# Neighbourhood attention with the probabilities as the stationary operand

### Which function is being tuned?

```python
s_win = jnp.einsum('bjqhd,bjkhd->bhjqk', q_r, k_blk).astype(jnp.float32) * scale
s_win = jnp.where(mask, s_win + bias.astype(jnp.float32)[None], -jnp.inf)
s_ctx = jnp.einsum('bjqhd,bchd->bhjqc', q_r, k_c).astype(jnp.float32) * scale
p = jax.nn.softmax(jnp.concatenate([s_win, s_ctx], axis=-1), axis=-1).astype(v.dtype)
return (jnp.einsum('bhjqk,bjkhd->bjqhd', p[..., :nk], v_blk)
        + jnp.einsum('bhjqc,bchd->bjqhd', p[..., nk:], v_c))
...
y_lat = jnp.moveaxis(o, 0, 1).reshape(B, S, D) @ w_out
```

### What does the change do?

The probabilities are no longer divided by their sum before they are turned. In the product with the values the turned probabilities are stationary (128 keys x 128 queries) and the values move, 64 columns and a 65th column of ones, which gives the sum of the exponentials. The heads come out as tokens x features; VectorE scales them by the reciprocal of the 65th column, and one more transpose for each step turns them back. High and low parts are made at each step (128 columns) rather than at each second one (256). The bias addition and the maximum are one instruction, which starts from the maximum of the context half. The ordering of a gate row (one ScalarE instruction) moves from the attention into the output projection, in two halves.

```diff
         def exps2(n):
...
                 act.activation(A(PR2 + (n % 2) * 1024 + i * 512, 512), banks[PAIR_BANKS[n % 2] + i][:, :], ACT.Exp,
-                               bias=small[:, o + 2 + i:o + 3 + i], scale=1.0,
-                               accum_out=small[:, o + 4 + i:o + 5 + i]).then_inc(exp_done, 1)
+                               bias=small[:, o + 2 + i:o + 3 + i], scale=1.0).then_inc(exp_done, 1)
-        def head_pair_out(t):
-            act.wait_ge(pv_done, before + 2 * t + 2)
-            act.activation(XH[:, t, :], banks[6 + t % 2][:, 0:T], ACT.Copy).then_inc(xh_ready, 1)
+        def heads_out(n):
+            act.wait_ge(heads_turned, n + 1)
+            act.activation(step_part(XH, n), attended_turned(n), ACT.Copy).then_inc(xh_ready, 1)
...
-            if n == 9:
-                order_gate(0)
...
-        product(stages["na_o"], None, 1, then=stages["ffn.0.1"], both=True)
+        for half in range(2):
+            product(stages["na_o"], None, 1 + 2 * half, 3 + 2 * half)
+            order_half_gate(0, half)
+        product(stages["na_o"], None, 5, then=stages["ffn.0.1"], both=True)
...
         def maxes2(n):
...
-            for i in range(2):
-                bank = banks[PAIR_BANKS[n % 2] + i]
-                dve.wait_ge(scores_ready, before + 2 * n + i + 1)
-                step(tt_op(bank[:, 0:T], bank[:, 0:T], A(BIAS + (qb * HEADS2 + 2 * t + i) * T, T), ADD))
-            for i in range(2):
-                dve.wait_ge(dve_step, steps.n - 1)
-                step(dve.reduce_max(small[:, o + i:o + i + 1], banks[PAIR_BANKS[n % 2] + i][:, :], AX.X))
-            settle()
-            dve.tensor_scalar(small[:, o + 2:o + 4], small[:, o:o + 2], -1.0, None, MUL).then_inc(negmax_ready, 1)
-        def normalise2(n):
-            o = 8 * (n % 4)
-            dve.wait_ge(exp_done, 2 * before + 2 * n + 2)
-            step(dve.reciprocal(small[:, o + 6:o + 8], small[:, o + 4:o + 6]))
+            first = PAIR_BANKS[n % 2]
+            dve.wait_ge(scores_ready, before + 2 * n + 2)
+            step(dve.reduce_max(small[:, o:o + 2], bank[:, first:first + 2, T:2 * T], AX.X))
             settle()
             for i in range(2):
-                p = A(PR2 + (n % 2) * 1024 + i * 512, 512)
-                dve.tensor_scalar(p, p, small[:, o + 6 + i:o + 7 + i], None, MUL).then_inc(probs_ready, 1)
+                local = banks[first + i][:, 0:T]
+                step(dve.tensor_tensor_reduce(local, local, A(BIAS + (qb * HEADS2 + 2 * t + i) * T, T), 1.0,
+                                              small[:, o + i:o + i + 1], ADD, ALU.max,
+                                              accum_out=small[:, o + 4 + i:o + 5 + i]))
+            settle()
+            dve.tensor_scalar(small[:, o + 2:o + 4], small[:, o + 4:o + 6], -1.0, None, MUL).then_inc(negmax_ready, 1)
+        def scale_heads(n):
+            o = 8 * (n % 4)
+            dve.wait_ge(pv_done, before + n + 1)
+            step(dve.reciprocal(small[:, o + 6:o + 8].unsqueeze(2), attended(n)[:, :, HEAD_DIM2:HEAD_DIM2 + 1]))
+            settle()
+            if n >= 2:
+                dve.wait_ge(heads_turned, n - 1)
+            tt_op(A(SCALED + (n % 2) * P, P).rearrange("p (i w) -> p i w", i=2), attended(n)[:, :, 0:HEAD_DIM2],
+                  small[:, o + 6:o + 8].unsqueeze(2).broadcast_to([P, 2, HEAD_DIM2]), MUL).then_inc(heads_scaled, 1)
         maxes2(0)
         lo(stages["na_o"], 0)
-        normalise2(0)
         maxes2(1)
         maxes2(2)
         for n in range(HEADS2):
-            if n + 1 < HEADS2:
-                normalise2(n + 1)
+            if n:
+                scale_heads(n - 1)
             if n + 3 < HEADS2:
                 maxes2(n + 3)
-            if n % 2 == 0 and n:
-                rest_of_head(n // 2 - 1)
-        rest_of_head(KT - 1)
+            if n >= 2:
+                rest_of_heads(n - 2)
+        scale_heads(HEADS2 - 1)
+        rest_of_heads(HEADS2 - 2)
+        rest_of_heads(HEADS2 - 1)
...
         def turn_probs2(n):
             for i in range(2):
-                pe.wait_ge(probs_ready, 2 * before + 2 * n + i + 1)
+                pe.wait_ge(exp_done, 2 * before + 2 * n + i + 1)
...
         def values2(n):
             t, qb = divmod(n, 2)
-            if qb == 0 and t >= 2:
-                pe.wait_ge(xl_ready, made["na_o"] - KT + t - 1)
+            if n >= 2:
+                pe.wait_ge(heads_scaled, n - 1)
+                pe.wait_ge(xl_ready, made["na_o"] - HEADS2 + n - 1)
             for i in range(2):
                 pe.wait_ge(pt_copied, 2 * 8 + 2 * n + i + 1)
-            for kt in range(4):
-                for i in range(2):
-                    last = pe.matmul(banks[6 + t % 2][64 * i:64 * i + 64, qb * P:(qb + 1) * P],
-                                     A(VNAT + kt * D + (2 * t + i) * HEAD_DIM2, HEAD_DIM2),
-                                     A(PT2 + (n % 2) * 1024 + i * 512 + kt * P, P), start=kt == 0, stop=kt == 3)
+                for kt in range(4):
+                    last = pe.matmul(attended(n)[:, i, :], A(PT2 + (n % 2) * 1024 + i * 512 + kt * P, P),
+                                     value_rows_of(kt)[:, 2 * t + i, :], start=kt == 0, stop=kt == 3)
             last.then_inc(pv_done, 1)
+        def turn_heads(n):
+            pe.wait_ge(heads_scaled, n + 1)
+            pe.transpose(attended_turned(n), A(SCALED + (n % 2) * P, P), ident[:, :]).then_inc(heads_turned, 1)
...
             values2(n)
+            if n:
+                turn_heads(n - 1)
+        turn_heads(HEADS2 - 1)
```

More of the change, by code:

```diff
@@ L224, in operands_made @@
                   (f"query.{l}", KT)]
-    order += [(name, KT) for name in ("ffn.0.0", "ffn.0.0.x", "kv_ctx", "qkv", "na_o", "ffn.0.1", "ffn.1.0", "conv_in",
+    order += [(name, HEADS2 if name == "na_o" else KT) for name in ("ffn.0.0", "ffn.0.0.x", "kv_ctx", "qkv", "na_o", "ffn.0.1", "ffn.1.0", "conv_in",
                                       "conv_o", "ffn.1.1")]
@@ L416, in build @@
     CTX, BIAS, X2, TAB2, RMS2 = 0, 2048, 10240, 14336, 16128
-    QT, KTL, KTC, TMP, VNAT = 16384, 18432, 22528, 26624, 28672
-    ZSQ = VNAT
+    QT, KTL, KTC, TMP, VNAT = 16384, 18432, 22528, 26624, 28608
+    VALUE_ROW = HEADS2 * (HEAD_DIM2 + 1)
+    ZSQ = 28672
+    SCALED = RMS2
     PR2, PT2 = 10240, 12288
@@ L459, in build, with value_rows_of, attended, attended_turned @@
     token_sums = tiles(SUMS, TT, D)
+    def value_rows_of(kt):
+        return A(VNAT + kt * VALUE_ROW, VALUE_ROW).rearrange("p (h w) -> p h w", w=HEAD_DIM2 + 1)
+    def attended(n):
+        return banks[6 + n % 2][:, 0:2 * (HEAD_DIM2 + 1)].rearrange("p (i w) -> p i w", w=HEAD_DIM2 + 1)
+    def attended_turned(n):
+        return banks[6 + n % 2][:, T:T + P]
+    def step_part(view, n):
+        t, qb = divmod(n, 2)
+        return view[:, t, qb * P:(qb + 1) * P]
     def turned_sum(o):
@@ L536, in build @@
     pv_done = sem("pv_done")
+    ones_ready = sem("ones_ready")
+    heads_scaled = sem("heads_scaled")
+    heads_turned = sem("heads_turned")
     pool_ready = sem("pool_ready")
@@ L1300, in order_gate, with order_half_gate @@
                            A(GATE_SPREAD, D).rearrange("p (w k) -> p k w", k=KT), ACT.Copy).then_inc(gate_ready, 1)
+        def order_half_gate(n, half):
+            act.wait_ge(gate_loaded, 32 * (n + 1))
+            ks = slice(KT // 2 * half, KT // 2 * (half + 1))
+            ordered = act.activation(A(GATE_ROW, D).rearrange("p (k w) -> p k w", w=P)[:, ks, :],
+                                     A(GATE_SPREAD, D).rearrange("p (w k) -> p k w", k=KT)[:, ks, :], ACT.Copy)
+            if half:
+                ordered.then_inc(gate_ready, 1)
         def token_statistics(n):
@@ L1359, in values @@
                 for half in range(2):
-                    act.activation(A(VNAT + (tokens + tt) * D + HALF * half, HALF), banks[2 * tt + half][:, :],
+                    heads = slice(HEADS2 // 2 * half, HEADS2 // 2 * (half + 1))
+                    act.activation(value_rows_of(tokens + tt)[:, heads, 0:HEAD_DIM2],
+                                   banks[2 * tt + half][:, :].rearrange("p (h w) -> p h w", w=HEAD_DIM2),
                                    ACT.Copy).then_inc(v_ready, 1)
@@ L1417, in _ @@
                 exps2(n + 2)
-            if n % 2 == 0 and n:
-                head_pair_out(n // 2 - 1)
-            if n == 9:
-                order_gate(0)
-        head_pair_out(KT - 1)
+            if n >= 2:
+                heads_out(n - 2)
+        heads_out(HEADS2 - 2)
+        heads_out(HEADS2 - 1)
         product(stages["na_o"], None, 0, 1)
         take_table(ACT.Sqrt)
-        product(stages["na_o"], None, 1, then=stages["ffn.0.1"], both=True)
+        for half in range(2):
+            product(stages["na_o"], None, 1 + 2 * half, 3 + 2 * half)
+            order_half_gate(0, half)
+        product(stages["na_o"], None, 5, then=stages["ffn.0.1"], both=True)
         boundary(0)
@@ L1711, in add_turned, with rest_of_heads @@
```

(13 more changed lines are left out.)

### Where does the old version spend its time?

How to read it: one execution, slowest core, us unless ns; L and a number is a source line. 1 busy time by engine, 2 the same in 40 slices (tenths; PEclk the granted TensorE clock), 3 DMA queues, 4 the chain that set the end, 5 groups by cost and what they waited for, 6 DMA issues and landing times.

```text
span 3448.2 us, 63008 instructions
## 1 busy us (share of the span) xinstructions
PE 3381.9 (98%) x21606; PEld 3029.3 (88%) x21606; DVE 2966.3 (86%) x6339; ACT 2088.8 (61%) x4400; POOL 210.4 (6%) x373
## 2 busy tenths in 40 slices
PE   9999999999999999999999999999999999999998
PEld 6989999988887988999998888998988788889887
DVE  7886989989988876989998988788888888888877
ACT  5554569965555564559985556544454755655555
POOL 0000111100000000111110000000001000000000
PEclk9999999999999999999999999999999999999999
DMA  8667666678886758776677777786766188687574
GB/s 320 206 229 233 226 217 195 192 256 294 282 288 207 250 172 265 226 228 195 192 233 264 269 266 236 241 272 227 252 226 230 47 275 271 226 266 226 178 238 152
DMA packets 250728, 798.99 MB, mean 232 GB/s; under 512 B 31472, under 2 KB 64240, under 8 KB 250368
## 3 DMA queue, kind: packets, MB, share of 16 engines
q1 hardware_dynamic: 230832, 738.82, 65.5%
q0 software_dynamic: 19664, 57.37, 4.9%
HBM read 759.87 MB, written 36.20 MB: 231 GB/s over the span
## 4 chain that ended last, share of the span: by engine, by line
PE 83%; DVE 11%; ACT 2%; DMA 2%; issue 2%; SPq 0%; DVEq 0%; ACTq 0%
PE bank L2752 12%; PE bank L2754 11%; PE bank L2753 11%; PE bank L2774 9%; PE bank L2867 8%; PE bank L2869 8%; PE bank L2868 8%; PE bank L2775 5%; DVE wl L1469 3%; PE bank L3160 2%; DMA raw<-stream 2%; PE bank L2777 1%; ACT wh L883 1%; DVE raw L1503 1%; PE bank L3143 1%
## 5 line engine op out<-in xcount | busy, mean ns | idle before, releaser
L883 ACT ACTIVATE wh<-raw 128x512 fp32r<-128x512 f32 x1916 | 1164.7, 629 | 803.9 <-PE bank L2869 347.6
L1469 DVE TENSOR_TENSOR wl<-raw,wh 128x512 fp32r<-128x512 f32 x1900 | 1257.5, 688 | 342.0 <-ACT wh L883 332.3
L2752 PE MATMUL bank<-XHL,wh 128*128 128x256 f32 x3104 | 888.7, 286 | 14.7 <-DVE wl L1469 10.1
L2754 PE MATMUL bank<-XHL,wl 128*128 128x256 f32 x3104 | 878.1, 283 | 0.0
L2753 PE MATMUL bank<-XHL,wh 128*128 128x256 f32 x3104 | 877.7, 283 | 0.0
L2752 PEld LDWEIGHTS bank<-XHL,wh 128*128 128x128 f32 x3104 | 593.0, 191 | 29.7 <-DVE wl L1469 12.2
L2753 PEld LDWEIGHTS bank<-XHL,wh 128*128 128x128 f32 x3104 | 593.6, 191 | 0.8
L2754 PEld LDWEIGHTS bank<-XHL,wl 128*128 128x128 f32 x3104 | 593.5, 191 | 0.0
L2867 PE MATMUL bank<-wh,AH 128*128 128x512 f32 x1464 | 574.6, 392 | 3.7 <-DVE wl L1469 0.9
L2868 PE MATMUL bank<-wl,AH 128*128 128x512 f32 x1464 | 570.5, 390 | 0.0
L2869 PE MATMUL bank<-wh,AL 128*128 128x512 f32 x1464 | 570.2, 389 | 0.0
(11 more groups left out here) (345 smaller groups left out, 4845.5 us busy)
## 6 DMA issues: line engine op xcount, KB each, us to landing
raw<-stream SPq DMA_DIRECT2D x1316, 512.0 KB, 4.5
side<-h_spill SPq DMA_DIRECT2D x256, 128.0 KB, 4.7
h_spill<-side POOLq DMA_DIRECT2D x252, 128.0 KB, 3.7
arena<-stream SPq DMA_DIRECT2D x24, 512.0 KB, 15.1
arena<-norm_rows POOLq DMA_DIRECT2D x40, 128.0 KB, 4.7
arena<-rpb POOLq DMA_DIRECT2D x16, 256.0 KB, 5.7
arena<-gate_spill POOLq DMA_DIRECT2D x10, 256.0 KB, 5.1
X<-x_t SPq DMA_DIRECT2D x2, 512.0 KB, 5.2
```

The source lines that it names most:

```text
L883: act.activation(wh[:, n % 4, :], raw[:, q % 4, HALF * half:HALF * (half + 1)], ACT.Copy).then_inc(hi_ready, 1)
L1469: tt_op(wl[:, n % 4, :], raw[:, q % 4, HALF * half:HALF * (half + 1)], wh[:, n % 4, :].bitcast(F32), SUB).then_inc(lo_ready, 1)
L2752: pe.matmul(out, wh[:, n % 4, a:b], moving_h, start=start, stop=False, skip_group_check=check)
L2754: return pe.matmul(out, wl[:, n % 4, a:b], moving_h, start=False, stop=stop, skip_group_check=check)
```

### How long did it take before?

| | us |
|---|---|
| median of 3 executions | 3447.31 (3447.08 to 3449.76) |
| the profiled execution's own time | 3449.98 |
| its span in the trace | 3448.2 |
| the attention's steps in the span | about 2662 to 2723 |
| busy in 2677 to 2723 (46 us): PE / PEld / DVE / ACT | 44.25 / 34.28 / 40.37 / 37.66 |
| granted clock there | 1.00 |
| granted clock in 2662 to 2677 | 0.89 |

### Faster or slower?

New time over old: 1.0087, so slower.

The changed kernel takes 3475.58 us (median of 4 executions, 3475.15 to 3479.02) against 3447.19 for the kernel before: 28.4 us more, a ratio of 1.0087 with a 95% interval of 1.0074 to 1.0099. Slower was forecast, but 11 us and not 28.

The account below looks back on a forecast made before the run. TensorE was taken to bound the attention at about 3.95 us a step: 16 x 0.75 = 12 us more, about 2 back at the start, about 1 lost at the end, net about +11. Predicted 3458.5 us, between 3453 and 3464.

Parts of the forecast that it names:

- TensorE alone sets it: Attention step: with VectorE relieved to about 2.7 us, TensorE's work sets the step at about 3.95 us.
- a wait for the extra transpose: Attention step on TensorE: the added transpose together with its wait costs 0.1 to 0.25 us.
- the 11 forecast: Whole kernel: the change makes it about 11 us slower net, with chance 0.84 of slower.
- The term of the stationary loads: Product with the values: loading 128 stationary columns paces sixteen passes at 113 ns, 1.8 us, 0.8 more a step.
- the turning of the probabilities: Attention step on TensorE: eight loads of 128 columns, counted at 1.03 us as before.
- the first division: Start of the attention: it no longer delays the first turning, which gives back about 2 us.
- the last scalings: End of the attention: the output projection waits about 1 us for the last scaling and turning.
- relieving VectorE: Attention step: divisions go and the maximum shrinks, leaving VectorE about 2.7 us, while TensorE sets the step.
- the 3.2 us a step: VectorE before the change: two maxima of 0.68 us, two divisions of 0.48, two additions of 0.42, nearly full.

### Why was the prediction right in direction and wrong in size?

**The main cause: a wait that the change made, and that the prediction did not look for.** In the changed kernel the product with the values waits at every step, from the third on, for the low part of the heads of two steps earlier, because both use the same PSUM bank. (The low part is what is left when VectorE subtracts ScalarE's high part from the heads.) On VectorE that low part was queued behind the next maximum, which waits for scores that TensorE makes at the head of the same step. A step became a round through two engines and took 5.40 us in the trace, with TensorE idle for 1.23 us ahead of the product in nine of eleven steps. With the low part put ahead of the maximum, and nothing else changed, the kernel was 12.0 us slower than the kernel before (3457.72 us) instead of 28.4 (3475.58 us), a step took 3.93 us, and the attention 70.1 us instead of 87.5.

**The step that failed.** The prediction said "a step becomes about 3.95 us, TensorE alone sets it". It added up each engine's work in a step and took the largest sum. The 3.95 is right for TensorE's work (3.93 measured with the wait gone), but "alone" is not. The diff shows a wait on the low part in front of the product at every step from the third on. Before, it stood in front of every second product only, on the head pair two before, whose low part VectorE had made two steps earlier. The diff also shows the low part as the last call of VectorE's loop. The prediction puts a price on a wait for the extra transpose (0.1 to 0.25 us with its work) and none on a wait of the product. Eleven steps at 5.40 us rather than the 3.94 of an early step without the wait are 16 us, nearly all of the gap between the 11 forecast and the 28 measured.

**A smaller part is the clock.** In two steps of the changed kernel, after several with TensorE idle for 1.2 us each, the granted clock fell from the 2.4 GHz level to the 1.2 GHz level for a time. These two took 6.16 and 6.05 us, 1.4 us more than two of 5.40: the scores and the turning ran longer (1.90 us where 1.13 is usual, 1.95 where 1.09 is). First come two stretches of the changed kernel, the attention from its third step on and 5 us of a slow step, then that of the kernel with the low part ahead (us, busy times, granted clock, DMA share, GB/s):

```profile
2677.00:2747.00 70.00, 57.02 (x432) 47.75 (x433) 29.77 (x111) 32.41 (x64) 0.00 (x0) 0.95 0.00 1
2715.00:2720.00 5.00, 4.65 (x26) 3.40 (x25) 2.47 (x9) 1.71 (x4) 0.00 (x0) 0.66 0.01 3
```

```profile
2677.00:2731.00 54.00, 52.82 (x445) 46.72 (x444) 31.42 (x115) 32.56 (x67) 0.00 (x0) 1.00 0.00 1
```

With the wait gone the mean clock there is 1.00, so in these traces the fall went with the wait and was not a cause of its own.

**What was right.** The term of the stationary loads held. A pass with 128 stationary and 65 moving columns takes 109 to 113 ns, where one with 64 stationary and 128 moving columns took 64, so the product grew from 1.02 us to 1.74 a step. Widening the moving operand to 128 columns added only about 0.05 us a step. The Trainium skill, in "TensorE: Matmul & The Clock Gate", section "LDWEIGHTS (loading the stationary operand)", gives the load as the number of stationary columns over 1.2 in ns, which is 107 for 128 columns and 53 for 64; this case's trace agrees for 128 (109 to 113) and lies above it for 64 (64). Without the wait the kernel was 12.0 us slower than before (ratio 1.0029, 1.0016 to 1.0041), close to the 11 forecast: that is the price of the product's new form with the extra transpose, which took 0.20 us a step (0.1 to 0.25 was forecast). Leaving out half of the product's passes took 8.8 us of the 12.0 back.

Some of the agreement is luck. The prediction's terms, 3.07 us of TensorE's work as before, 0.8 more for the product and 0.1 to 0.25 for the extra transpose, add up to 3.97 to 4.12 us, not 3.95; the turning of the probabilities, counted at 1.03 us as before (129 ns a load, slower than the 113 it was said to go at), took 0.93. At the start of the attention 2.4 us came back with the low part ahead, where about 2 was forecast from the first division alone; but in that stretch the kernel before ran at a granted clock of 0.67 to 0.76 for 6 us and the other at 1.00 throughout, so the division's share stays open. At the end TensorE waited 0.74 and 0.47 us for the last scalings, where 1 was forecast.

That relieving VectorE would by itself shorten a step next to nothing, which the sum took for granted, was right as well. The one-step bias and maximum, put alone into the kernel before, gave 3444.21 us against 3445.74, a ratio of 0.9995 (0.9986 to 1.0005). The trace shows why. In the kernel before, steps of 3.11 us alternate with longer ones, here 3.32 and then 3.11 from one turning to the next:

```profile
2695.00 1.09 PE L3260 MATMUL bank<-ident,arena 128*128 128x128 f32 x8
...
2698.32 1.09 PE L3260 MATMUL bank<-ident,arena 128*128 128x128 f32 x8
...
2701.43 1.09 PE L3260 MATMUL bank<-ident,arena 128*128 128x128 f32 x8
```

With VectorE relieved they all take 3.11, and TensorE is busy without a gap (35.00 us of the 35 from 2674 to 2709). VectorE was also less full than the 3.2 us a step that the prediction gave it: that is a sum of single durations which overlap, and the busy times of the same three groups (20.5, 14.1 and 12.2 us over 16 steps) make 2.9.

**Why the wait could not just be dropped.** The Trainium skill, in "PSUM — Partial Sum Buffer", section "PSUM bank collisions raise a hardware error", asks that accesses of two engines be kept apart by bank and group of 32 partitions and not by address. Here the product's output and the turned heads lie in the same bank and partitions, at different columns. What no run here shows is a collision; what the runs show is the price of keeping them apart in the wrong order, 16 to 17 us, and that another order on VectorE avoids it.

### What carries over to other kernels?

Where a change adds a wait, ask what the awaited instruction stands behind on its own engine, and follow that engine's queue back until it either ends or comes round to the waiting engine in the same step; a sum of busy times by engine cannot show such a round. A wait that reaches two steps back looks harmless. Here it made the step as long as the round, 5.40 us in place of 3.94, because the awaited instruction was queued behind something of the same step, and a change of that queue's order repaired it.

When the operands of a small matmul are swapped, price the pass by a row with the same number of stationary columns: here a pass took 64 ns with 64 stationary and 128 moving columns, and 109 with 128 stationary and 65 moving. One difference was not taken apart: with 64 stationary columns the passes of the two heads took turns and wrote to two halves of the partitions, and the new ones do not, so the 64 ns may owe something to that.

### What did the runs show of the hardware?

- The profile named the 1.23 us wait "issue". The releaser was found by its end: the awaited VectorE instruction ended at 2685.55 and the load began at 2685.62. Moving that instruction forward made the wait vanish.
- The combined addition and maximum over 256 columns is shown as two records, the main one of 0.49 us and a read of its accumulator of 0.14; two in a row start 0.41 us apart, and the read starts with the second. A plain addition of before took 0.42, two in a row 0.76 together.
- Taking eight of sixteen passes away saved 0.35 us a step (3.93 to 3.58) and not 8 x 0.109 = 0.87, because the next round, through VectorE's maximum, ScalarE's exponentials and high part and VectorE's low part, was only 0.35 us shorter than TensorE's work.
